# Convolution projections before attention, and softplus shared out anew between VectorE, ScalarE and TensorE

### Which function is being tuned?

```python
# D_MODEL 1024, SEQ 1024, N_META 16, 8 attention heads of 64; float32 throughout
u = rms_norm(h, g_mix) @ w_in                  # h: 16 meta tokens, then the sequence
c_b, c_c, c_x, p_in, q, k, v = split(u)        # widths 256, 256, 256, 256, 512, 512, 512
y_conv = c_b * causal_dwconv(c_c * c_x, w_conv)          # three taps
y_pool = multiscale_pool(p_in, w_pool, pool_scale)
# attention, per head:
z = (q @ k.T) * HEAD_DIM ** -0.5
log_keep = where(mask, log_sigmoid(-z), 0.0)   # minus softplus(z)
between = cumsum(log_keep, axis=keys, reverse=True) - log_keep
a = where(mask, exp(log_sigmoid(z) + between), 0.0)
y_attn = a @ v
h = h + concat(y_conv, y_pool, y_attn) @ w_out
m = rms_norm(h, g_mlp) @ w_up
h = h + square(relu(m)) @ w_down               # D_FF 4096
out = rms_norm(h, g_final)[N_META:]
```

### Which lines change?

Four things change together.

- Of the six convolution units, cc and cx of both halves now run before the slots, between the key units; cb of both halves comes last. The convolution itself (the taps) is then computed before the slots as well, in buffers of its own. 64 k steps are left for the slots instead of 96, eight in each up to slot 6. The logits of three tiles are issued a slot later or share a slot, the output projection's chunks move to slots 8, 9, 10 and 12, and the splits of the first five deep chunks to slots 8 to 12.
- Softplus was ln(1 + exp(min(z, 20))), and then the maximum with z. It is now ln(1 + exp(-|z|)) + max(z, 0): VectorE's cap is gone, and ScalarE reads the logits with Abs.
- The pad, a number added per row, was an operand of VectorE's and ScalarE's instructions for four tiles. It is now a matmul of a diagonal matrix with ones, which starts the tile's logits in PSUM.
- The rounded hi copy of softplus is made on ScalarE, no longer on VectorE.

```diff
--- before.py
+++ after.py
...
@@ -51,10 +50,9 @@
 V_CHUNKS = 4
 Q_AT = V_CHUNKS
 POOL_AT = Q_AT + PAIRS
-K_AT = POOL_AT + 2
-CONV_UNITS = [("cc", 0), ("cx", 0), ("cb", 0), ("cc", 1), ("cx", 1), ("cb", 1)]
-CONV_AT = K_AT + PAIRS
-OUT_AT = CONV_AT + len(CONV_UNITS)
+PROJECTIONS = [("pool", 0), ("pool", 1), ("k", 0), ("cc", 0), ("cx", 0), ("k", 1), ("cc", 1), ("cx", 1), ("k", 2), ("k", 3),
+               ("cb", 0), ("cb", 1)]
+OUT_AT = POOL_AT + len(PROJECTIONS)
 DEEP_AT = OUT_AT + 3
 MLP_AT = OUT_AT + KT
 FG = D_FF // BANK
...
@@ -229,10 +227,9 @@
 
     K_CUTS = [(0, 352), (352, 352), (704, 336)]
     ROW_CUTS = [(5, N_META, BANK), (6, N_META + BANK, BANK), (7, 0, N_META)]
-    K_UNITS = [("k", p, c) for p in range(PAIRS) for c in range(3)]
-    UNITS = [("pool", 0), ("pool", 1)] + K_UNITS[:2] + [("map", 0)] + K_UNITS[2:] + CONV_UNITS
+    UNITS = [unit + cut for unit in PROJECTIONS for cut in ([(c,) for c in range(3)] if unit[0] == "k" else [()])]
+    UNITS.insert(UNITS.index(("k", 0, 2)), ("map", 0))
     UNIT_ATTN = UNITS.index(("k", 2, 0))
-    UNIT_CONV = UNITS.index(("cc", 0))
     X_PARTS = [(0, 0, HEAD_X), (0, HEAD_X, 256), (0, HEAD_X + 256, LP - HEAD_X - 256)] + [(k, 0, LP) for k in range(1, KT)]
     FIRST = sum(k == 0 for k, _, _ in X_PARTS)
     WARM_STEPS = 10
@@ -275,7 +272,7 @@
 
     def pad(t):
         b = TILES[t % NT][-1]
-        return None if b > 0 else vec[0:rows(b), (PAD0 if b == 0 else PADM):(PAD0 if b == 0 else PADM) + 1]
+        return None if b > 0 else pad_bf[0:rows(b), 0 if b == 0 else 1, 0:rows(b)]
 
     def piece(view, t, b, a):
         o = offset(t, b) + a * width(b)
...
@@ -301,8 +299,7 @@
         return [k for k, i in OUT_SLOTS.items() if i == s]
 
     def chunk_unit(u):
-        kind, i = UNITS[u][:2]
-        return {"pool": POOL_AT, "k": K_AT}[kind] + i if kind in ("pool", "k") else CONV_AT + u - UNIT_CONV
+        return POOL_AT + PROJECTIONS.index(UNITS[u][:2])
 
     def k_rank(u):
         return sum(UNITS[i][0] == "k" for i in range(u))
@@ -313,7 +310,7 @@
     def splits_after(u):
         return [n for n in range(POOL_AT + RING_B, DEEP_AT) if last_unit(n - RING_B) == u]
 
-    EARLY_SPLITS = {11: (0, 1), 12: (2, 3), 13: (4,)}
+    EARLY_SPLITS = {8: (0,), 9: (1,), 10: (2,), 11: (3,), 12: (4,)}
 
     def splits_in(s):
         return ([n for u in units_in(s - 1) for n in splits_after(u)] + [DEEP_AT + i for i in EARLY_SPLITS.get(s, ())])
...
@@ -603,10 +601,23 @@
 
             def soft(t):
                 v = sp[0:trows(t), t % Z_RING, 0:cols(t)]
-                act.wait_ge(capped, t + 1)
-                nc.scalar.activation(v, v, ACT.Exp).then_inc(exp_made, 1)
+                act.wait_ge(z_ready, t + 1)
+                b = t - Z_RING
+                if b >= 0:
+                    act.wait_ge(sp_split, b + 1)
+                    act.wait_ge(later_added, b // NT * (NT - 1) + min(b % NT + 1, NT - 1))
+                nc.scalar.activation(v, psum[0:trows(t), Z_BANKS[t % Z_RING], 0:cols(t)], ACT.Abs).then_inc(abs_made, 1)
+                act.wait_ge(abs_made, t + 1)
+                nc.scalar.activation(v, v, ACT.Exp, scale=-1.0).then_inc(exp_made, 1)
                 act.wait_ge(exp_made, t + 1)
                 nc.scalar.activation(v, v, ACT.Ln, bias=1.0).then_inc(ln_made, 1)
+
+            def softplus_hi(t):
+                r, w = trows(t), cols(t)
+                act.wait_ge(sp_made, t + 1)
+                if t >= 2:
+                    act.wait_ge(s_ready, t - 1)
+                nc.scalar.activation(sp_hi[0:r, t % 2, 0:w], sp[0:r, t % Z_RING, 0:w], ACT.Copy).then_inc(sp_hi_made, 1)
 
             def weights(t):
                 act.wait_ge(s_ready, t + 1)
@@ -614,10 +625,7 @@
                     act.wait_ge(a_used, t - 1)
                 r, w = trows(t), cols(t)
                 src, dst = psum[0:r, Z_BANKS[t % Z_RING], 0:w], a_buf[0:r, t % 2, 0:w]
-                if pad(t) is None:
-                    nc.scalar.activation(dst, src, ACT.Exp).then_inc(a_made, 1)
-                else:
-                    nc.scalar.activation(dst, src, ACT.Exp, bias=pad(t)).then_inc(a_made, 1)
+                nc.scalar.activation(dst, src, ACT.Exp).then_inc(a_made, 1)
 
             def features_hi(g):
                 act.wait_ge(a_used, NT * (g + 1))
@@ -633,9 +641,12 @@
 
             soft(0)
             soft(1)
+            softplus_hi(0)
             for s in range(SLOTS):
                 if s + 2 < SLOTS:
                     soft(s + 2)
+                if s + 1 < SLOTS:
+                    softplus_hi(s + 1)
                 weights(s)
                 if s == NT:
                     features_hi(0)
@@ -738,6 +749,9 @@
                 nc.vector.tensor_copy(x_meta[:, :, c], src.bitcast(F32)).then_inc(packed, 1)
             dve.wait_ge(consts_made, 8)
             nc.vector.tensor_copy(neg_tri[:], neg_f[:]).then_inc(tri_made, 1)
+            nc.vector.memset(ones_bf[:], 1.0).then_inc(pad_made, 1)
+            for i, column in enumerate((PAD0, PADM)):
+                nc.vector.tensor_scalar(pad_bf[:, i, :], ident_bf[:], vec[:, column:column + 1], None, ALU.mult).then_inc(pad_made, 1)
 
 
             def own(n):
@@ -766,10 +780,11 @@
             dve.wait_ge(v_meta_made, 1)
             nc.vector.tensor_tensor(v_meta[0:N_META, :], v_meta[0:N_META, :], psum[0:N_META, 2, :], ALU.add).then_inc(v_meta_made, 1)
             split_lo(Q_AT + 3)
+            split_lo(POOL_AT)
             for i, (bank, c0, w) in enumerate(ROW_CUTS):
                 dve.wait_ge(row_ready, 1)
                 nc.vector.tensor_copy(r_row[:, c0:c0 + w], psum[:, bank, 0:w]).then_inc(r_ready, 1)
-            for n in range(POOL_AT, POOL_AT + RING_B):
+            for n in range(POOL_AT + 1, POOL_AT + RING_B):
                 split_lo(n)
             dve.wait_ge(r_ready, len(ROW_CUTS))
 
@@ -813,7 +828,6 @@
 
                 both = psum[:, u % 2, 0:2 * NB * n].rearrange("p (s b t) -> p b t s", s=2, b=NB)
                 if (kind, j) == ("cc", 0):
-                    dve.wait_ge(z_ready, NT)
                     link(nc.vector.tensor_tensor(r_sq[:], own(OWN + 2), own(OWN + 2), ALU.mult))
                 dst = {"cc": cc, "cx": prod, "cb": mixed[:, j, :].rearrange("p (b t) -> p b t", b=NB)}[kind]
                 link(nc.vector.tensor_reduce(dst[:], both, AXIS.X, ALU.add))
@@ -823,14 +837,14 @@
                 elif kind == "cx":
                     link(nc.vector.tensor_tensor(prod[:], prod[:], cc[:], ALU.mult))
                 else:
-                    link(nc.vector.tensor_tensor(dst, dst, conv[:], ALU.mult))
+                    link(nc.vector.tensor_tensor(dst, dst, conv[:, j], ALU.mult))
 
             def convolve(j):
                 w = [vec[:, TAPS + 3 * j + i:TAPS + 3 * j + i + 1] for i in range(3)]
-                link(nc.vector.tensor_scalar(conv[:], prod[:, :, 0:OWN], w[0], None, ALU.mult))
+                link(nc.vector.tensor_scalar(conv[:, j], prod[:, :, 0:OWN], w[0], None, ALU.mult))
                 for i in (1, 2):
-                    link(nc.vector.scalar_tensor_tensor(conv[:], prod[:, :, i:i + OWN], w[i], conv[:], ALU.mult, ALU.add))
-                link(nc.vector.tensor_tensor(conv[:], conv[:], own(OWN), ALU.mult))
+                    link(nc.vector.scalar_tensor_tensor(conv[:, j], prod[:, :, i:i + OWN], w[i], conv[:, j], ALU.mult, ALU.add))
+                link(nc.vector.tensor_tensor(conv[:, j], conv[:, j], own(OWN), ALU.mult))
 
             def save_mixer(u):
                 kind, j = UNITS[u]
@@ -852,34 +866,26 @@
                                         ALU.subtract).then_inc(mixed_split, 1)
 
             for u in range(UNIT_ATTN):
-                for n in splits_after(u):
-                    split_lo(n)
                 if UNITS[u][0] == "k":
                     save_k(u)
                 else:
                     save_mixer(u)
+                for n in splits_after(u):
+                    split_lo(n)
                 if u == 1:
                     queries_lo()
+                if UNITS[u][0] == "cx":
+                    convolve(UNITS[u][1])
             for u in units_in(-1):
                 save_k(u)
-
-            def cap(t):
-                r, w = trows(t), cols(t)
-                dve.wait_ge(z_ready, t + 1)
-                b = t - Z_RING
-                if b >= 0:
-                    dve.wait_ge(sp_split, b + 1)
-                    dve.wait_ge(later_added, b // NT * (NT - 1) + min(b % NT + 1, NT - 1))
-                nc.vector.tensor_scalar(sp[0:r, t % Z_RING, 0:w], psum[0:r, Z_BANKS[t % Z_RING], 0:w], 0.0 if pad(t) is None else pad(t),
-                                        Z_CAP, ALU.add, ALU.min).then_inc(capped, 1)
 
             def softplus(t):
                 r, w = trows(t), cols(t)
                 g, o = t // NT, 2 * OWN * (TILES[t % NT][0] + 1)
                 v = sp[0:r, t % Z_RING, 0:w]
                 dve.wait_ge(ln_made, t + 1)
```

(46 more changed lines are left out.)

### What does the profiler show before the change?

The page is one execution under the profiler, slowest core; times in us unless marked ns, Lnnn a source line. Parts: engine busy times, 40 slices in busy tenths (PEclk is TensorE's granted clock), DMA queues, the critical chain, the costliest instruction groups (busy, mean ns, idle before and its releaser), DMA issues.

```text
span 292.4 us, 3880 instructions; the slowest of 8 cores (289.6 to 292.4 us)
## 1 busy us (share of the span) xinstructions
PE 273.8 (94%) x1420; PEld 229.3 (78%) x1420; DVE 203.7 (70%) x292; ACT 167.9 (57%) x228; POOL 45.1 (15%) x56
## 2 busy tenths in 40 slices
PE   7999999989999999999998586999999999998982
PEld 3788888669999999999898563678888888876851
DVE  4578307175720364359999998799999888777983
ACT  3566778454122333325566273878967777676762
POOL 6000000100212233132121140004203202020100
PEclk9999999999999959999999799999999999999998
DMA  6999995339220200022329876759999999999901
GB/s 178 304 300 326 334 300 202 100 101 244 88 58 16 72 0 2 0 72 50 95 76 327 259 270 208 255 191 258 303 353 326 337 348 336 326 335 315 342 17 72
DMA packets 17075, 59.19 MB, mean 202 GB/s; under 512 B 2320, under 2 KB 2448, under 8 KB 17056
## 3 DMA queue, kind: packets, MB, share of 16 engines
q1 hardware_dynamic: 17056, 58.94, 61.8%
HBM read 58.41 MB, written 0.52 MB: 202 GB/s over the span
## 4 chain that ended last, share of the span: by engine, by line
PE 42%; DVE 26%; DMA 21%; issue 5%; ACT 4%; SPq 0%; DVEq 0%; ACTq 0%
DMA raw<-w_all 19%; PE psum L1103 15%; PE psum L1004 13%; DVE rc_lo L708 8%; DVE rb_lo L708 5%; PE psum L1127 2%; DMA x_raw<-xt 2%; DVE sp L881 2%; ACT rc_hi L525 2%; PE psum L1026 2%; DVE sp_lo L899 2%; PE psum L1161 1%; PE psum L1052 1%; PE psum L1256 1%; PE psum L1036 1%
## 5 line engine op out<-in xcount | busy, mean ns | idle before, releaser
L708 DVE TENSOR_TENSOR rc_lo<-raw,rc_hi 128x1024 fp32r<-128x1024 f32 x49 | 61.8, 1289 | 8.1 <-ACT rc_hi L525 7.2
L708 DVE TENSOR_TENSOR rb_lo<-raw,rb_hi 128x1024 fp32r<-128x1024 f32 x39 | 47.3, 1228 | 21.8 <-ACT rb_hi L525 20.8
L525 ACT ACTIVATE rc_hi<-raw 128x1024 fp32r<-128x1024 f32 x49 | 50.4, 1056 | 10.9 <-DMA raw<-w_all 10.8
L1103 PE MATMUL psum<-xt_hl,rb_hi 128*128 128x352 f32 (+2 forms) x224 | 53.6, 326 | 1.0 <-DVE rb_lo L708 1.0
L525 ACT ACTIVATE rb_hi<-raw 128x1024 fp32r<-128x1024 f32 x39 | 40.8, 1056 | 16.7 <-PE psum L1103 10.7
L1103 PEld LDWEIGHTS psum<-xt_hl,rb_hi 128*128 128x128 f32 x224 | 39.3, 195 | 1.5 <-DVE rb_lo L708 1.4
L1103 PE MATMUL psum<-xt_hl,rb_lo 128*128 128x352 f32 (+2 forms) x112 | 36.1, 322 | 0.0
L1004 PE MATMUL psum<-wv_hi,xt_hl 128*128 128x512 f32 x112 | 35.2, 394 | 0.1
L513 POOL TENSOR_TENSOR m_buf<-m_buf 128x512 f32<-128x512 f32 x8 | 13.7, 1718 | 84.6 <-ACT m_buf L678 84.6
L1004 PEld LDWEIGHTS psum<-wv_hi,xt_hl 128*128 128x128 f32 x112 | 21.1, 188 | 5.2 <-issue 0.5
L1004 PE MATMUL psum<-wv_lo,xt_hl 128*128 128x512 f32 x56 | 22.0, 393 | 0.0
(11 more groups left out here) (191 smaller groups left out, 549.8 us busy)
## 6 DMA issues: line engine op xcount, KB each, us to landing
raw<-w_all SPq DMA_DIRECT2D x91, 512.0 KB, 9.2
row<-x_rows SPq DMA_DIRECT2D x9, 512.0 KB, 6.3
x_raw<-xt SPq DMA_DIRECT2D x7, 520.0 KB, 12.0
x_tok<-x_rows SPq DMA_DIRECT2D x1, 512.0 KB, 5.1
g_final_b<-g_final SPq DMA_DIRECT2D x1, 512.0 KB, 10.5
out<-o_buf SPq DMA_DIRECT2D x2, 256.0 KB, 2.2
head<-head SPq DMA_DIRECT2D x1, 396.0 KB, 3.7
x_raw<-xt SPq DMA_DIRECT2D x1, 256.0 KB, 5.2
```

Of the source, the lines that this page charges most:

```text
L525: nc.scalar.activation(parts(n)[0], raw[raw_slot(n)][:], ACT.Copy).then_inc(hi_done, 1)
L708: nc.vector.tensor_tensor(lo, raw[raw_slot(n)][:], hi.bitcast(F32), ALU.subtract).then_inc(lo_done, 1)
L1103: ins = nc.tensor.matmul(dst, w, x, start=(k == 0 and i == 0), stop=(k == KT - 1 and i == len(passes) - 1))
```

### What were the times without the change?

| quantity | value |
|---|---|
| time, median of 3 runs | 298.72 us (297.28 to 299.21) |
| the profiled execution's own time | 294.13 us |
| its span, slowest core | 292.4 us |
| TensorE busy | 273.8 us (94%) |
| VectorE busy | 203.7 us (70%) |
| ScalarE busy | 167.9 us (57%) |
| GpSimd busy | 45.1 us (15%) |
| moved by DMA | 59.19 MB, mean 202 GB/s |

### What was expected?

VectorE was taken to bound the attention slots, DMA with TensorE full from about 200 us. VectorE shedding about 14 us ends attention 6 to 9 us earlier, about 8 us at the end: 298.7 to 291 us, 8 in 10 between 284 and 297.

### What happened to the run time?

Run time went up by 1.1%.

The changed kernel is slower: 1.0107 times the kernel before, 95% interval 1.0072 to 1.0142. The forecast, 291 us from 298.7 us, was a ratio of 0.974. In some executions of either kernel a die runs at a lower granted clock, which puts the plain medians of 12 runs at 304.07 us after and 296.86 us before; the ratios use the others alone, which took 298 to 300 us after the change and 294 to 297 us before.

The account below looks back on a forecast made before the run.

Parts of the forecast that it names:

- TensorE's sum stays the same: Whole kernel: TensorE's total work was to stay unchanged but for four pad matmuls, under 1 us.
- early slots near 5.8 us: Early attention slots: with VectorE no longer the bound, they go at TensorE's pace, near 5.8 us with eight key steps.
- 6 us less two for the lateness: Ahead of the slots: 32 convolution steps were to cost TensorE some 6 us there.
- What bounds the kernel where the change acts is VectorE: Attention slots and 160 to 165 us: VectorE sets the pace, busy 4.90 and 4.79 of 5 us.
- 14 us shed, worth 6 to 9 us: Attention: VectorE sheds about 14 us, some 8 from softplus and 6 from convolution; attention ends 6 to 9 us earlier.
- move forward only as raw buffers come free: Transfers after attention: they start earlier only as raw buffers free up, helped by earlier deep splits; about 8 us.
- about 8 us are counted at the end: End of the kernel: about 8 us of the earlier attention end was to remain, 298.7 less 8 being 291.
- The way to the other side: Late slots: softplus round trip costs some 1 us more than saved, extra projections not won back; about 302 us; slower 0.05.
- ScalarE had room for Abs: Attention slots: ScalarE gains Abs and the hi copy, 0.9 us a slot, and has the room.

### Why was the prediction wrong?

**The main cause.** The new order puts the last unit of the key projections directly ahead of the logits that read it, in slot 4 of the 14. TensorE then waits 2.3 us for VectorE, ScalarE and GpSimd to scale and split these keys, and its clock falls to 0.51 behind the wait (145 to 150 us). The slot took 10.6 us where it had taken 4.1 us. With all projection steps of the slots one slot earlier the changed kernel's slot took 5.4 us (1.1 us of this because it now held lighter steps), and its time fell from 1.011 to 0.985 of the kernel before (interval 0.975 to 0.994), 2.6%. Wait and clock make up an estimated 5.5 us of slots 4 and 5: 2.3 us of waiting, and 1.8 and 1.4 us that these slots got back when only the wait was filled with matmuls.

**"TensorE's sum stays the same", and early slots near 5.8 us.** The sum was right: with the keys earlier, at a clock of 0.98, TensorE was busy 272.2 us, against 273.8 us before. The pace was right too, as far as it went: the slots ahead of the bad one took 5.6, 6.6, 5.9 and 4.9 us, and 3.6 us of the 4.7 us by which the changed kernel came late to slot 0 were won back at slot 4 (medians of the eight cores; the forecast had 6 us less two for the lateness). The failed step is that a sum of work was taken for a time: the forecast counted the key steps that moved into the slots and never asked where the last one ends. The diff and the trace before had it. Old order: last key unit at 129.7 us, the logits at 133.4 us behind other work; new shares: 48 key steps at eight a slot end in slot 4, and the logits of tile 7 were put in slot 4.

**The clock.** The forecast had no term for it. Filling the 2.3 us with eleven matmuls whose result nobody reads left the wait as it was and kept the clock at 1.00; that alone brought the changed kernel from 1.011 to 1.002 (interval 1.000 to 1.004). The Trainium skill ("TensorE: Matmul & The Clock Gate", section "What's actually happening") says that a monitor sets TensorE's clock by how busy it has been lately; these two traces agree, 0.51 at 145 to 150 us behind the idle stretch and 1.00 with it filled.

**"What bounds the kernel where the change acts is VectorE": 14 us shed, worth 6 to 9 us.** This step failed too. The size was about right: from slot 0 to slot 13 VectorE was busy 54.7 us before and 42.1 us after, and 48.4 us with the new softplus alone (profiled cores). The bound was wrong. The forecast read it from VectorE's 4.90 of 5 us at 140 to 145 us, but the same row has TensorE at 5.00 of 5. Up to slot 9 the trace before shows no idle time of TensorE at all; behind it 7.2 us, 6.4 of them for VectorE. So the bound was read rightly for 160 to 165 us and wrongly for the slots ahead of that. With the new softplus alone, in the old order, slots 0, 3, 4, 5 and 7 took the same time to 0.01 us, the way to slot 8 got 1.3 us longer by pad matmuls and a wait for ScalarE, and the way from there to slot 13 got 2.1 us shorter. The slots took 67.7 instead of 68.5 us, and the kernel gained 0.75% (ratio 0.9925, interval 0.987 to 0.998), about 2 us.

**Transfers "move forward only as raw buffers come free", and about 8 us are counted at the end.** The transfers moved back. The last four raw buffers open with the last logits, and those came at 171.6 us instead of 161.0 us, as slots had slipped and the first two output chunks now stood ahead of them. DMA moved 7 GB/s at 160 to 165 us. Yet such a delay put into the kernel before cost 0.2% (interval -0.3% to +0.7%), and the MLP took the same time in all of them, 97.0 us before, 97.1 us after and 96.6 us with the delay alone (medians of the eight cores; the 99.0 us of the slowest core after the change are the longest of the eight). So what is lost ahead of the MLP reaches the end as it is: 3.8 us late at its start, 3.7 us at its end. In that the forecast was right.

**The way to the other side.** The forecast's 302 us rested on the hi copy behind ScalarE's work for a later tile. Such waits are there, 8.7 us in all on VectorE, 5.0 of them at the bad slot, where they follow from the late logits; TensorE didn't wait for that copy. In the old order the same softplus went with a gain, so it is no loss by itself. But the new order with the old softplus took 1.004 (interval 0.999 to 1.009) and with the new one 1.011, so there it may cost something; the intervals overlap. That its result lies near the 302 us of this rival doesn't make the rival right. ScalarE had room for Abs: the forecast had no table load for it, and there was none. The Trainium skill ("ScalarE: Activation LUTs", section "Table sets: the hidden batching unit") has abs in every set, and in the trace Exp starts 0.04 us after Abs ends (130.96 to 131.00 us).

**What stays open.** Even with the keys earlier the gain is 1.5% and not 2.6%. Whether, and why, the new softplus loses in the new order what it wins in the old one (0.7% each) isn't shown. In all kernels of the new order the slot that now holds the first output chunk took 7.4 to 8.7 us on the profiled cores, where it had taken 3.6 us without that chunk, and the clock fell to about 0.5 near it. From there to slot 13 the changed kernel is still 1.6 us faster than before (21.9 instead of 23.6 us, medians of the eight cores), so the earlier chunks don't lose on the whole; what they would bring elsewhere was not tried.

### What carries over to other kernels?

When work is reordered on an engine that runs in order, list for each moved piece its last producer and its first reader, and the chain of other engines between them; here that chain was 2.3 us, and in the old order 3.7 us of other work lay over it. Count the clock behind such a wait too: here filling the gap was worth 0.9%. A busy share of 96% on one engine doesn't make it the bound: look in the same row whether the other engine ever idles, and for whom. Here TensorE did so only from slot 9 on, and only those slots got shorter when VectorE was relieved.

### What did the runs show of the hardware that was not expected?

In the changed kernel an idle stretch of 2.3 us, followed by small logits matmuls (32 to 96 columns each), went with a clock of 0.51 through 145 to 150 us; the same small matmuls behind filler at full width ran at 1.00. Shorter waits stood ahead of the lower clock too: in slot 8 of the changed kernel TensorE waited 0.56 and 0.47 us, and the clock of 160 to 165 us was 0.51. At the lower level an eight-matmul stretch of convolution steps took 1.7 us (145.1 to 146.8 us) instead of 0.9 us (142.9 to 143.8 us, filled).
